# Second MLP, up products of blocks 1 to 7: two 64-row products in place of each 128-row one, four units in a group

### What is the reference?

```python
def squared_relu_mlp(x, w1, w2):
    return jnp.square(jax.nn.relu(x @ w1)) @ w2
...
    for layer in range(DEPTH):        # DEPTH = 2, D_MODEL = 1024, D_MLP = 4096
...
        x = layer_norm(DEEPNORM_ALPHA * x + mix, ln1_g[layer], ln1_b[layer])
        x = layer_norm(DEEPNORM_ALPHA * x + squared_relu_mlp(x, mlp_w1[layer], mlp_w2[layer]),
                       ln2_g[layer], ln2_b[layer])
```

### What was edited?

In blocks 1 to 7 a new function `four_packed` makes a block's four units together. Each product over 128 rows of the contraction becomes two over 64 rows, one on rows 0 to 63 and one on rows 64 to 127 of the array. It goes in four turns of 32 products: in turn 0 unit 0 takes its first row halves on the upper rows while unit 1 takes its second row halves on the lower rows, turn 1 is the same for units 2 and 3, and turns 2 and 3 give each unit its other half, summed in the same bank. A turn that comes back to a pair of banks waits for the turn that used them before (`quad_mm`). The four units of a block have banks 4, 5, 6 and 7 for themselves. Units 0 and 1 are complete after turn 2, units 2 and 3 after turn 3.

```diff
--- before.py
+++ after.py
@@ -211,6 +211,8 @@
 def bank_of(u):
 
     key = UNITS[u][0]
+    if key[0] == "up1" and key[1]:
+        return 4 + key[2]
     if key[0] in ("h", "gc", "gb"):
         return 6 + (u + 1) % 2
     if key[0] == "v1":
@@ -496,7 +498,7 @@
         po_hi, po_lo, yq_hi, yq_lo = sem("po_hi"), sem("po_lo"), sem("yq_hi"), sem("yq_lo")
         b_copy, hidq_hi, hidq_lo, hs_ready = sem("b_copy"), sem("hidq_hi"), sem("hidq_lo"), sem("hs_ready")
         bias_hi, bias_lo = sem("bias_hi"), sem("bias_lo")
-        pad_zero, part_mm = sem("pad_zero"), sem("part_mm")
+        pad_zero, part_mm, quad_mm = sem("pad_zero"), sem("part_mm"), sem("quad_mm")
         down_mm, half_mm, tail_mm, gb_in = sem("down_mm"), sem("half_mm"), sem("tail_mm"), sem("gb_in")
         tail_low, tail_stats, tail_root, tail_out = sem("tail_low"), sem("tail_stats"), sem("tail_root"), sem("tail_out")
         head_stats, head_root, head_out = sem("head_stats"), sem("head_root"), sem("head_out")
@@ -1928,6 +1930,33 @@
                 if k == nk - 1:
                     last.then_inc(unit_mm, 1)
 
+            quads = [0]
+
+            def four_packed(keys, weights, src, half):
+
+                nk = len(weights[0])
+                before = quads[0]
+                for turn, pair in enumerate(((0, 1), (2, 3), (1, 0), (3, 2))):
+                    if turn < 2:
+                        for i in pair:
+                            free_bank(keys[i])
+                            ready(weights[i][0][0])
+                    else:
+
+                        pe.wait_ge(quad_mm, before + 2 * (turn - 1))
+                    for k in range(nk):
+                        order = ((0, 2 * half), (1, half)) if k < nk - 1 else ((1, half), (0, 2 * half))
+                        for n, (a, w) in enumerate(order):
+                            for row in range(2) if turn < 2 else (1, 0):
+                                i = pair[row]
+                                t, o = weights[i][k]
+                                r = slice(row * HD, row * HD + HD)
+                                last = pe.matmul(unit_bank(keys[i])[:, 0:w], ws(t)[r, a, o:o + P], src[r, k, 0:w],
+                                                 start=(turn < 2 and k == 0 and n == 0), stop=(turn >= 2 and k == nk - 1 and n == 1))
+                                if k == nk - 1 and n == 1:
+                                    last.then_inc(quad_mm if turn < 2 else unit_mm, 1)
+                quads[0] += 4
+
             def two_products(keys, weights, src, cols, parts):
 
                 c0, w = cols
@@ -2410,9 +2439,11 @@
                         packed(("up1", 0, 2), chunks(up_tile(0) + 2), XQB, None, part, NTB)
                         if 0 in part:
                             variance(4)
-                for j in range(0 if b_ else 3, 4 if b_ < N_HB else 0):
-                    ready(up_tile(b_) + j)
-                    packed(("up1", b_, j), chunks(up_tile(b_) + j), XQB, half=NTB)
+                if b_ == 0:
+                    ready(up_tile(0) + 3)
+                    packed(("up1", 0, 3), chunks(up_tile(0) + 3), XQB, half=NTB)
+                else:
+                    four_packed([("up1", b_, j) for j in range(4)], [chunks(up_tile(b_) + j) for j in range(4)], XQB, NTB)
                 if b_ == 1:
                     pe.wait_ge(pad_zero, 2)
                 if 0 < b_ < N_HB - 1:
```

### What did one profiled run look like?

How to read it: one execution, slowest core, us unless ns; L and a number is a source line. 1 busy time by engine, 2 the same in 40 slices (tenths; PEclk the granted TensorE clock), 3 DMA queues, 4 the chain that set the end, 5 groups by cost and what they waited for, 6 DMA issues and landing times.

```text
span 1005.3 us, 17480 instructions; the slowest of 8 cores (1003.6 to 1005.3 us)
## 1 busy us (share of the span) xinstructions
PE 989.6 (98%) x6998; PEld 940.7 (94%) x6998; DVE 569.6 (57%) x1199; ACT 464.9 (46%) x896; POOL 0.2 (0%) x4
## 2 busy tenths in 40 slices
PE   8999999999999999999999999999999999999997
PEld 8998888899999999999999999999999789898895
DVE  4437564375973343434343434459857479887575
ACT  3425543331663515242424333336635586777571
POOL 0000000000000000000000000000000000000000
PEclk9999999999999999999999999999999999999999
DMA  8814122144414352525241523124248987777540
GB/s 237 248 44 131 43 69 87 55 100 138 124 48 117 98 122 85 126 85 126 85 126 63 129 64 103 41 66 109 81 125 229 299 225 239 238 235 246 172 126 31
DMA packets 40428, 128.44 MB, mean 128 GB/s; under 512 B 6636, under 2 KB 11900, under 8 KB 39452
## 3 DMA queue, kind: packets, MB, share of 16 engines
q1 hardware_dynamic: 39772, 118.85, 39.8%
q10 hardware_dynamic: 576, 8.48, 4.0%
HBM read 123.79 MB, written 12.00 MB: 135 GB/s over the span
## 4 chain that ended last, share of the span: by engine, by line
PE 91%; DVE 4%; DMA 2%; ACT 1%; SPq 1%; issue 1%; DVEq 0%
PE PS L1910 61%; PE PS L1926 9%; PE PS L1945 5%; PE PS L2386 4%; PE PS L2380 3%; DMA XE<-in_x 2%; PE PS L2001 1%; PE PS L2083 1%; PE PS L2330 1%; PE PS L2057 1%; SPq L613 1%; PE PS L2288 1%; PE PS L2090 1%; PE PS L2062 0%; DVE WSB L1222 0%
## 5 line engine op out<-in xcount | busy, mean ns | idle before, releaser
L1910 PE MATMUL PS<-XS,WSB 128*128 128x300 f32 x1824 | 256.8, 301 | 0.0
L1910 PEld LDWEIGHTS PS<-XS,WSB 128*128 128x128 f32 x1824 | 253.5, 188 | 0.9
L1910 PE MATMUL PS<-XS,WSA 128*128 128x300 f32 (+2 forms) x1392 | 229.6, 322 | 3.4 <-DVE XS L1241 2.4
L1910 PEld LDWEIGHTS PS<-XS,WSA 128*128 128x128 f32 x1392 | 213.1, 188 | 13.5 <-DVE XS L1241 3.5
L1910 PE MATMUL PS<-HID,WSA 128*128 128x300 f32 x1152 | 161.5, 300 | 0.0
L1910 PEld LDWEIGHTS PS<-HID,WSA 128*128 128x128 f32 x1152 | 159.6, 188 | 0.0
L1222 DVE TENSOR_TENSOR WSA<-WR,WSA 128x1024 fp32r<-128x1024 f32 x93 | 113.2, 1221 | 27.4 <-ACT WSA L768 26.5
L768 ACT ACTIVATE WSA<-WR 128x1024 fp32r<-128x1024 f32 x92 | 95.3, 1048 | 67.8 <-PE PS L1910 39.5
L1392 DVE TENSOR_TENSOR Z<-Z,PS 128x300 f32<-128x300 f32 x144 | 66.2, 466 | 100.8 <-PE PS L1910 83.9
L955 ACT ACTIVATE RT<-PS 128x300 f32<-128x300 f32 x64 | 26.8, 419 | 200.8 <-PE PS L1910 200.7
L1475 DVE TENSOR_TENSOR HID<-ST,HID 128x300 fp32r<-128x300 f32 x64 | 30.1, 471 | 126.9 <-ACT HID L964 126.9
(11 more groups left out here) (323 smaller groups left out, 1067.7 us busy)
## 6 DMA issues: line engine op xcount, KB each, us to landing
WR<-in_w SPq DMA_DIRECT2D x179, 512.0 KB, 4.7
TBD<-in_tbd SPq DMA_DIRECT2D x4, 1024.0 KB, 7.7
out_d_ks<-in_cache_d_k ACTq DMA_DIRECT2D x8, 510.0 KB, 6.7
out_d_vs<-in_cache_d_v ACTq DMA_DIRECT2D x8, 510.0 KB, 7.8
TH<-in_th SPq DMA_DIRECT2D x11, 296.0 KB, 4.9
KCD<-in_kc SPq DMA_DIRECT2D x4, 640.0 KB, 8.1
VCD<-in_vc SPq DMA_DIRECT2D x5, 512.0 KB, 6.6
TBS<-in_tbs SPq DMA_DIRECT2D x8, 288.0 KB, 3.2
```

Of the source, the lines that this page charges most:

```text
L1910: last = pe.matmul(unit_bank(key)[:, 0:w], ws(t)[:, a, o:o + P], src[:, b_, k, c0:c0 + w], start=(k == 0 and n == 0), stop=(k == nk - 1 an ...
```

### What were the times without the change?

| | |
|---|---|
| time, median of 3 runs | 1008.99 us (1008.27 to 1010.11) |
| profiled execution: span of the slowest core | 1005.3 us (all cores 1003.6 to 1005.3) |
| TensorE busy with matmuls / with weight loads | 989.6 us (98%) / 940.7 us (94%) |
| VectorE / ScalarE busy | 569.6 us (57%) / 464.9 us (46%) |
| chain that ended last | TensorE 91%, VectorE 4%, DMA 2%; L1926 has 9% of the span |
| mean granted TensorE clock | 0.996 |

### What was predicted before the run?

The prediction took TensorE to hold the chain of waits in this stage; -6.7 + 1.2 + 1.5 + 1.9 = -2.1 us gave 1006.9 us, between 999 and 1016 (faster 0.53, same 0.12, slower 0.35).

### Faster or slower?

Change in run time: +0.84%.

The change makes the kernel slower: 1018.08 us (median of 4, 1015.55 to 1018.45) against 1009.3 us before, a ratio of 1.0084 (95% interval 1.0069 to 1.0100), which is 8.5 us (7.0 to 10.1) or 0.84%.

What follows compares the result with a forecast made beforehand.

Steps and rivals of the forecast that it cites:

- Step 1: Up products of blocks 1 to 7: a couple of 372 and 186 columns takes 250 ns, not 280; -6.7 us.
- strongest way to the other side: Up products: loads bind halves like the whole array, couple stays 280 ns, only costs remain; 1013.5 us; slower had 0.35.
- the three costs: Against the gain: half-array borders +1.2 us, the wait at block 1 +1.5 us, the end of block 7 +1.9 us.
- Step 2: Borders in seven blocks: going over to half-array products and back costs 7 x 0.17 = +1.2 us.
- Step 3: Block 1, turn 1: TensorE idles 4 us, not 1.69, for bank 7, then runs at a lower clock; +1.5 us.
- Step 4: End of block 7: units 2 and 3 finish together, fourth hidden unit at 988.2, its down products due 986.3; +1.9 us.

### Why was the prediction wrong?

The prediction was 1006.9 us, 2.1 us faster, in a range of 999 to 1016; measured were 1018.08 us, 8.5 us slower by the ratio. The change won nothing, because a couple of products (one of 372 columns and the one of 186 behind it) takes 280 ns in both forms, and it brought costs. The main cost is at block 1, the first block that was changed: TensorE waits there for the bank of the last unit of block 0, 4.1 us in place of 1.9, and runs on at half clock for longer than before. That stage takes 3.7 us more, of 7.4 us in the whole second MLP, and with block 1 alone put back the kernel took 1010.7 us against 1006.79 before on the same chip, so that 4.9 us of the 8.5 came back, give or take 2. With blocks 1 and 7 both put back, five blocks by halves were left, and they cost 1.9 us (0.9 to 2.8) and won nothing.

**Step 1, a couple takes 250 ns in place of 280, -6.7 us: this step failed; it was 0.** The couple took 280 ns before and 280 ns after (a turn of 8 couples is 2.24 us), for 232 ns of streams. The two halves do run side by side, as was read from the score products: their starts are 3 to 15 ns apart, 4 in the median. But of the 48 ns, 25 go with the weight load: with loads of 64 in place of 128 columns the couple fell to 256 ns, with the halves and with the whole array alike. A load has the same length on 64 rows as on 128 (186 and 189 ns), and each half needs as many of them as the whole array did. The other 23 ns stayed in both forms too.

The Trainium skill, page "TensorE: Matmul & The Clock Gate", section "LDWEIGHTS (loading the stationary operand)", gives the length of a load as columns divided by 1.2 in ns, which makes 107 ns for 128; by its section "Step-by-step: what each phase is for", the number of rows does not matter. The traces agree in what a column costs: the records last 189 and 186 ns for 128 columns and 135 and 132 ns for 64, each time on 128 and on 64 rows, which is 0.84 ns a column on top of a constant of about 80.

What misled was a comparison of products of another kind. In the attention scores, plain fp32 pairs on 64 rows start 209 ns apart at 256 columns, and this was set against one plain fp32 product on all rows, whose second pass starts 328 ns after the first at 300 columns, as if the whole array had a gap that the halves lack. But the kernel before has eight such products on a core. In five of them the distance is 327 to 357 ns; in the other three it is 252, for 250 ns of stream at two cycles a column. Timeline of TensorE on core 6, one of either kind, with 0.74 and 0.67 us for the two passes:

```profile
268.77 0.74 PE L2126 MATMUL PS<-LSM,ONES 128*128 128x300 f32 x2 [0.46 <-issue]
677.63 0.67 PE L2143 MATMUL PS<-LQS,ONES 128*128 128x300 f32 x2
```

So the whole array runs these passes without a gap as well, and the comparison showed no gain of the halves. Nor does a pair that starts every 209 ns say anything of a 186-column fp32r stream, which lasts 78 ns, less than the 108 ns that two loads of 128 columns start apart. The prediction had the right reading as its strongest way to the other side ("the load behind the 186 columns binds each half as it binds the whole array") and gave it the smaller chance. Even that way, 1013.5 us, was too low, since the three costs were put at 4.6 us in all and measured about 7.5.

**Step 2, going over to half-array products and back, +1.2 us: the mechanism was right, the size was about half.** Each period of a block is 0.37 to 0.41 us longer (18.46 for 18.09 us; 0.16 in the one with other products between), about 0.1 us at the start of the first turn, 0.1 at the end of the last, and 0.1 between down and up products. Over seven blocks that is about 2.5 us, of which 2.1 us lie behind block 1. The Trainium skill, page "TensorEngine Tiling (Array Packing)", section "Key Properties", says that changing the tiling mode drains TensorE; the about 0.1 us at each change fits that.

**Step 3, the wait at block 1, +1.5 us: the mechanism was right, it was mis-sized: +3.7 us in the median core.** A block's four units now need four banks at once; bank 7 is freed by the sum of unit 3 of block 0, and that came where it was expected, since VectorE and ScalarE have the same work as before. On the slowest core TensorE stood from 858.54, the end of turn 0, to 862.67: 4.13 us, where the gap was 1.86 us before, +2.3 (counted from where the last product's stream is over, so a little more than the idle times 3.98 and 1.69 of the profile). Then the three turns left took 9.86 us in place of 6.7 to 6.8, a loss of 3.0 us to the slow clock, where 48 products behind the shorter idle time before took 8.41 us in place of 6.73, a loss of 1.7 us; that is +1.3. With the borders this makes the 3.9 us between the two slowest cores (26.27 and 22.36). The prediction took the slow stretch to be as long as before. That held on three of the eight cores, which took 24.9 to 25.0 us, 2.6 us more than 22.35; on the other five the half clock held about twice as long. The rest is in the forecast's own sum: the end of the wait at 859.0, three turns at the usual 2.24 us and 1.4 us of slow clock end at 867.1, which is 1.9 us behind 865.2 and not 1.5, and the borders come on top. The Trainium skill, page "TensorE: Matmul & The Clock Gate", part "The HAM clock gate", tells of half rate (1.2 GHz) after idle time; that agrees with the granted clock of 0.50.

**Step 4, the end, +1.9 us: right, a little large.** The down products behind block 7 took 1.7 us more. The fourth hidden unit was there at 997.03, its products were due at 995.73 and started at 997.18. With block 7 put back as well the stage had its old length, 17.95 us.

The terms as measured, 3.7 at block 1, 2.1 in the six periods behind it and 1.7 at the end, make 7.5 us. About 1 us of the 8.5 is not in the second MLP of the median core. It lies before it or in the spread between cores, and no experiment looked for it.

### What carries over to other kernels?

Splitting a 128-row product into two 64-row products side by side saved nothing here: streams and loads stayed as long as they were, and there were borders to pay. Where a couple is bound by its loads, look at the number of weight columns loaded for each column streamed, which the row split leaves alone. And when units are grouped so that several finish together and need all their buffers at once, look at the two ends first: at the first group, for the last buffer to come free and for the clock behind the idle time, and at the last group, for the chain that can only start when the group is done.

### What did the runs show of the hardware?

- The gap that goes with the load is not where it was looked for. The step behind the 186-column product is 85 ns in all four forms, on the whole array and on halves, with loads of 128 and of 64 columns (its stream is 78); the step behind the 372-column one is 196 ns with loads of 128 columns and 171 with loads of 64 (its stream is 155). With loads of 128 columns the two loads of a couple start about 3 and 111 ns after the start of the 186-column product. A possible reading is that the load which the short product needs queues behind the one before it; the trace does not say which load belongs to which product, so this is not shown.
- Loads of 64 columns leave 171 and 85 ns, 23 ns a couple above the streams, on halves as on the whole array. This was not tried further. In the kernel before, runs of equal products with loads of 128 columns start 13 or 14 ns above their streams as well (138 ns at 300 columns, 227 at 512), so two such products would make about 27; by that estimate little of the 23 ns is special to this couple.
- An idle time of TensorE can cost more than itself, and not on every core. Behind 1.7 us of idle time, five of the eight cores of the kernel before got the half clock and took 22.35 us from the first up to the first down product; the other three kept the full clock and took 21.0. Behind 4.0 us, in the change, all eight got it, and five of them for about twice as long. With the 64-column loads in the halves, behind 4.2 us, all eight got it and four of them for the longer time. With block 1 put back four cores got it (0, 2, 5 and 7, 22.35 us) and four did not (21.0); with blocks 1 and 7 put back three got it, and on the whole array with 64-column loads, behind 1.9 us, none. Windows of the run with block 1 alone put back, core 0 and core 1, both behind 1.7 us of idle time:

```profile
857.30:860.40 3.10, 3.10 (x13) 3.10 (x13) 2.87 (x9) 2.12 (x6) 0.00 (x0) 0.50 0.75 248
857.30:860.40 3.10, 3.10 (x23) 2.92 (x22) 2.88 (x8) 2.21 (x5) 0.00 (x0) 1.00 0.71 209
```

In the same 3.1 us the first core gets through 13 products and the second through 23. Why one core gets the half clock and another does not, behind the same wait, is not shown.
